# Banked tasks moved within the attention steps, and the feed-forward loop written as a hardware loop, in a streaming encoder kernel

## The chip, the cores and the metric

The kernel runs on one core of a Trainium2 chip. The measure is the device time of one execution in microseconds (us). Before the change three executions took 1497.76, 1499.27 and 1502.91 us; the median is 1499.27.

The core has TensorE (PE, matrix products; PEld is its loading of weights), VectorE (DVE), ScalarE (ACT), GpSimd (POOL) and SyncE (SP, which here issues the transfers). Each runs a program of its own, in order; they meet at semaphores, which one instruction raises when it is done and another waits for.

## The reference, cut to what matters

One layer of a chunked audio-style encoder, for 1024 new frames of one stream and 32 frames of another that has 256 earlier frames in a cache. Everything is fp32, with a model width of 1024.

```python
u = rmsnorm(h, g_attn)
z = u @ w_in                      # q, k, v of both groups and the forget logits
# group A, "forgetting": 8 heads x 64, causal, cache of 256 rows
s = q @ k.T * ATTN_SCALE + (c[q] - c[k])         # c = cumsum(log_sigmoid(f + b_forget))
oa = softmax(where(k <= q, s, NEG_INF)) @ v
# group B, "window": 8 query heads, 2 kv heads x 64, own chunk of 64 and the 2 before
s = q @ k.T * ATTN_SCALE + bias[t5_bucket(k - q)]
m = max(s.max(-1), sink); e = exp(s - m)
ob = e / (e.sum(-1) + exp(sink - m)) @ v
h = h + concat(rmsnorm(oa, g_out_a), rmsnorm(ob, g_out_b)) @ w_out
u = rmsnorm(h, g_ffn)
h = h + (silu(u @ w_gate) * (u @ w_up)) @ w_down      # 1024 -> 2816 -> 1024
y = rmsnorm(h, g_final)                               # also returned: new k, v, logf, window buffers
```

## The kernel before

**Tiles and precision.** The 1056 tokens are nine tiles (eight of 128 and one of 32), or three chunks of 384, 384 and 288 tokens. Every product of fp32 matrices is three matmuls (L526 to L528, `product`): each operand is split into a high part, rounded to fp32r, and a low part, the rest. ScalarE makes high parts (names in `_hi`, and `ph`), VectorE or GpSimd the low ones (`_lo`, `pl`).

**Stretches.** Norm and transposes come first (0 to 50 us), then the forget gates, masks and first projections (to 105). Next are the window steps `w`, s = 0 to 19 (to 238), a lead-in of nine x steps, -9 to -1 (to 284), and the forgetting steps `x`, v = 0 to 61 (to 565). Output projection and residual follow (to 706), the feed-forward part (to 1472) and the last norm and stores. The projections of `w_in` aren't a stretch: they are cut into steps of three matmuls and laid between the attention work as filling (`FILL_W`, `FILL_X`; `project` places them, `fill` issues them; a step has 384 or 288 columns).

**A step.** A window step s has the scores of its first block of keys (L647), then of its second block if it has one, and the values of step s - 1. `minima` forms negated scores for the row minima (the negated softmax maxima) of step s + 2 of the window group (kind `mw`, L632), and for a segment of the forgetting group (`mx`, L685). A `task` is a transpose or a cast through a bank: `otw` and `otx` turn a unit's outputs back (L605), `amw` and `amx` turn the row offsets that `minima` left (L605 too; ScalarE copies them out at L1055 and L1059 as `am_w` and `am_x`), `fk`, `fv` and `fc` turn projected keys, values and the cached keys of the forgetting group (L540, L578), copied out at L1061 among others. Scores need `am_w` or `am_x` of their own unit.

**Banks.** PSUM has eight banks. Tasks take bank 4 or 5 in turn; `minima` takes both. Who held a bank before is kept in `held`, and `bank_waits` makes from it the waits: for ScalarE's copies (`ev_act`), for VectorE's work on task banks (`ev_dve`), or for VectorE's reductions of those scores (`w_ttr`, `x_ttr`, L1476). Window scores use 2 and 3, projections 0 and 1.

**What sets the order.** `make_schedule` writes a table, PLAN, from a place to a list of items. A place is a step and a part of it, as `("w", s, 3)`. Each engine runs through the same steps and calls `items("w", s, part)` between its own pieces: ScalarE its exponentials (L1101, L1102 for the window, L1129 and L1130 for the forgetting group), VectorE its additions of the bias. SyncE loads weights and stores new rows of keys and values behind the places of their tasks.

```python
                items("w", s, 0)
                window_scores(WB0[s])
                items("w", s, 1)          # minima of s + 2
                items("w", s, 2)          # first half of the filling
                window_scores(WB0[s] + 1)
                items("w", s, 3)          # otw, amw, a turned task, the other half
                window_values(s - 1)
```

**Feed-forward.** The 2816 hidden columns are eleven groups q of 256. For each, `gate_up(q)` has 12 products of eight steps, and `down(q - 1)` has 24 products of two steps each, in banks 6 and 7 in turn: 16 of 384 columns and eight of 288. VectorE adds each to `outs` (L1682, and L1686 for the last 32 columns); the addition waits for `d_mm`, the product, and the next product in a bank waits for `d_y`, the addition. ScalarE does SiLU (L1289) and the high parts, VectorE the product (L1667). The middle loop, q = 1 to 8, has four passes of two groups each and is unrolled when the program is written: every semaphore value in it is a constant.

## Time and profile before

| | |
|---|---|
| median of three executions | 1499.27 us |
| profiled execution, its own time | 1497.76 us |
| span of its trace | 1496.0 us |
| granted TensorE clock, mean | 0.976 |
| TensorE busy | 1410.3 us (94%) |
| VectorE, ScalarE, GpSimd busy | 579.4, 477.5, 214.1 us |
| instructions in the trace | 22497 |
| instruction fetches, two queues | 72 and 31 packets, 1.18 and 0.25 MB |

The profile is of one execution, and its times are measured from the first instruction, so its span (1496.0) is a little less than that execution's own time (1497.76). Busy times of engines overlap. A row of a timeline gives the start of an instruction, how long it took, and in brackets how long the engine had been idle and what it then waited for. A row of the waits view gives engine, what was waited with and for, the total of idle time, how often, and the longest one.

### The profile page before, as it was taken

To read this page: it belongs to the slowest core of one execution; us is meant where nothing else is said; L and a number is where in the kernel's file an instruction comes from. 1 tells how busy PE (TensorE), PEld (TensorE's weight loads), DVE (VectorE), ACT (ScalarE), POOL (GpSimd) and SP (SyncE) were. 2 spreads that over 40 slices of the span, in tenths; PEclk is the share of its full clock that TensorE was granted. 3 is DMA by queue.
4 is the path that set the end of the run, shared out by engine and by line. 5 is a ranking of instruction groups with operands and counts; after the bars stand their busy time and mean duration, and the time that the engine had idled before them with its cause. 6 is when DMAs were issued, how large, how long until landed. Compare 5 with 4: busy or idle time off the path is not lost.

```text
span 1496.0 us, 22497 instructions
## 1 busy us (share of the span) xinstructions
PE 1410.3 (94%) x9041; PEld 1303.2 (87%) x9041; DVE 579.4 (39%) x1374; ACT 477.5 (32%) x1044; POOL 214.1 (14%) x317
## 2 busy tenths in 40 slices
PE   5989987999999887999999999999999999999996
PEld 3878876877888756887999999999999999999996
DVE  6235542323232334444325242433333342425155
ACT  6336552354545473433321212021211112111103
POOL 2125542253524250000000000000000000000000
PEclk9999999999999898999999999999999999999998
DMA  7621113111212043112221111111111202020002
GB/s 193 111 60 30 34 44 98 44 47 41 90 41 73 23 135 124 43 40 64 85 79 38 54 43 43 43 43 43 43 43 42 61 25 71 15 73 30 12 1 116
DMA packets 104687, 87.34 MB, mean 58 GB/s; under 512 B 14336, under 2 KB 95328, under 8 KB 104072
## 3 DMA queue, kind: packets, MB, share of 16 engines
q1 hardware_dynamic: 104584, 85.91, 19.9%
q8 instruction: 72, 1.18, 0.3%
q14 instruction: 31, 0.25, 0.1%
HBM read 71.10 MB, written 14.89 MB: 57 GB/s over the span
## 4 chain that ended last, share of the span: by engine, by line
PE 87%; DVE 4%; ACT 3%; issue 3%; DMA 2%; POOL 1%; SPq 0%; DVEq 0%; ACTq 0%
PE ps L526 27%; PE ps L527 25%; PE ps L528 25%; PE ps L719 2%; PE ps L846 2%; DVE ps L1476 1%; PE ps L685 1%; DMA out<-outb 1%; PE ps L647 1%; DMA out<-raw 1%; PE ps L731 1%; PE ps L605 1%; ACT sp_x L1130 1%; ACT ph_x L1129 1%; DVE sp_w L1488 1%
## 5 line engine op out<-in xcount | busy, mean ns | idle before, releaser
L1682 DVE TENSOR_TENSOR outs<-outs,ps 128x384 f32<-128x384 f32 (+1 forms) x264 | 134.6, 510 | 108.7 <-PE ps L528 108.7
L1667 DVE TENSOR_TENSOR gu<-ps,sg 128x384 f32<-128x384 f32 (+1 forms) x66 | 34.6, 525 | 238.1 <-PE ps L528 238.1
L1834 POOL TENSOR_TENSOR pl_x<-sp_x,ph_x 128x512 fp32r<-128x512 f32 (+5 forms) x120 | 102.2, 866 | 149.4 <-ACT sp_x L1130 147.8
L1295 ACT ACTIVATE h_hi<-gu 128x384 fp32r<-128x384 f32 (+1 forms) x66 | 32.9, 498 | 222.7 <-DVE gu L1667 222.7
L1129 ACT ACTIVATE ph_x<-ps,negc 128x512 fp32r<-128x512 f32 (+5 forms) x120 | 63.1, 526 | 83.9 <-PE ps L731 83.9
L526 PE MATMUL ps<-f_hi,ff0hi 128*128 128x384 f32 (+1 forms) x264 | 85.7, 325 | 0.0
L526 PE MATMUL ps<-f_hi,ff3hi 128*128 128x384 f32 (+1 forms) x264 | 85.6, 324 | 0.0
L526 PE MATMUL ps<-f_hi,ff1hi 128*128 128x384 f32 (+1 forms) x264 | 85.6, 324 | 0.0
L526 PE MATMUL ps<-f_hi,ff2hi 128*128 128x384 f32 (+1 forms) x264 | 85.6, 324 | 0.0
L1289 ACT ACTIVATE sg<-ps 128x384 f32<-128x384 f32 (+1 forms) x66 | 30.5, 465 | 171.7 <-PE ps L528 171.7
L527 PE MATMUL ps<-f_lo,ff0hi 128*128 128x384 f32 (+1 forms) x264 | 85.2, 323 | 0.0
L527 PE MATMUL ps<-f_lo,ff1hi 128*128 128x384 f32 (+1 forms) x264 | 85.2, 323 | 0.0
L527 PE MATMUL ps<-f_lo,ff2hi 128*128 128x384 f32 (+1 forms) x264 | 85.2, 323 | 0.0
L527 PE MATMUL ps<-f_lo,ff3hi 128*128 128x384 f32 (+1 forms) x264 | 85.2, 323 | 0.0
L528 PE MATMUL ps<-f_hi,ff0lo 128*128 128x384 f32 (+1 forms) x264 | 85.1, 322 | 0.0
L528 PE MATMUL ps<-f_hi,ff1lo 128*128 128x384 f32 (+1 forms) x264 | 85.1, 322 | 0.0
L528 PE MATMUL ps<-f_hi,ff2lo 128*128 128x384 f32 (+1 forms) x264 | 85.1, 322 | 0.0
L528 PE MATMUL ps<-f_hi,ff3lo 128*128 128x384 f32 (+1 forms) x264 | 85.1, 322 | 0.0
L526 PE MATMUL ps<-h_hi,ff4hi 128*128 128x384 f32 (+1 forms) x240 | 82.1, 342 | 0.6 <-DVE outs L1686 0.5
L526 PE MATMUL ps<-h_hi,ff5hi 128*128 128x384 f32 (+1 forms) x240 | 78.3, 326 | 0.0
L527 PE MATMUL ps<-h_lo,ff5hi 128*128 128x384 f32 (+1 forms) x240 | 77.5, 323 | 0.0
L527 PE MATMUL ps<-h_lo,ff4hi 128*128 128x384 f32 (+1 forms) x240 | 77.4, 322 | 0.0
(290 smaller groups left out, 3799.5 us busy)
## 6 DMA issues: line engine op xcount, KB each, us to landing
raw<-in_w_gate SPq DMA_DIRECT2D x22, 512.0 KB, 5.2
raw<-in_w_up SPq DMA_DIRECT2D x22, 512.0 KB, 5.0
raw<-in_w_down SPq DMA_DIRECT2D x22, 512.0 KB, 4.0
raw<-in_w_in SPq DMA_DIRECT2D x14, 512.0 KB, 3.9
cb<-c_scratch SPq DMA_DIRECT2D x4, 1312.0 KB, 6.6
xt<-in_x_prompt SPq DMA_DIRECT2D x8, 512.0 KB, 4.3
out<-outb SPq DMA_DIRECT2D x16, 256.0 KB, 2.4
raw<-in_w_out SPq DMA_DIRECT2D x8, 512.0 KB, 3.5
```

Source lines behind the costliest of these rows:

```text
L526: pe.matmul(out, wh, xh, start=start, stop=False)
L527: pe.matmul(out, wh, xl, start=False, stop=False)
L528: return pe.matmul(out, wl, xh, start=False, stop=stop)
L605: mm = pe.transpose(ps[0:m, b, (2 * kv + x) * P:(2 * kv + x + 1) * P], ot_w[kv][:, x * m:(x + 1) * m], ident[:])
L719: pe.matmul(ps[0:rows, b + h, 0:n], keys[i % 2][hs, k0:k0 + rows], queries[i % 2][hs, q], start=(part == 0), stop=False)
L846: mm = pe.transpose(ps[:, banks[j], k * m:(k + 1) * m], src[0:m, (4 * j + k) * P:(4 * j + k + 1) * P], ident[0:m, 0:m])
L1129: act.activation(ph_x[2 * (v % 2) + h][0:rows, 0:n], ps[0:rows, b + h, 0:n], ACT.Exp, bias=decay, scale=-1.0)
L1289: act.activation(sg[c][:, 0:n], bank(c, n), ACT.Silu).then_inc(S["g_sg"], 1)
L1295: act.activation(h_hi[par][:, f, c0:c0 + n], gu[(f + c) % 2][:, 0:n], ACT.Copy).then_inc(S["g_hi"], 1)
L1667: dve.tensor_tensor(gu[(f + c) % 2][:, 0:n], bank(3 + c, n), sg[c][:, 0:n], ALU.mult)\
L1682: add = dve.tensor_tensor(y, y, bank(6 + o % 2, whole * P).rearrange("p (t m) -> p t m", t=whole), ALU.add)
L1834: pool.tensor_tensor(pl_x[at][0:rows, 0:n], sp_x[at][0:rows, 0:n], ph_x[at][0:rows, 0:n].bitcast(F32), ALU.subtract).then_inc(S["x_pl"], 1)
```

## The change

**Places.** In `make_schedule`, the tasks of a window step (`otw`, `amw`, a turned `fk`) go to part 0, which every engine now runs behind its work on the first block of keys instead of ahead of it. Behind them stand the first half of the filling and then the minima (part 1), then the second block, then the other half (part 2) and the values. In an x step the tasks stand behind the scores as well, then half of the filling, the minima, and the other half; in the lead-in all of the filling precedes the minima.

**Loop.** The middle loop of the feed-forward part becomes `Fori` on TensorE, ScalarE, VectorE and SyncE: its body is there once and is run four times, with the group q counted in a register, so that the semaphore values in it are computed from a register. GpSimd has no part in it.

The diff, cut to its core (TensorE's loops stand for those of ScalarE and VectorE, which change in the same way):

```diff
--- before.py
+++ after.py
@@ make_schedule
-    def turned(place):
+    def turned(step, before):
 
         i, kind, t0, count = pending[0]
         x = 3 * w_fox(i, 0 if kind == "fk" else 2) + (t0 + count - 1) // 3
-        if x in done and done[x][:2] != place[:2]:
-            task(place, kind, i, t0, count)
+        if x in done and done[x][:2] != step and before:
+            task((*step, 0), kind, i, t0, count)
...
     for s in range(NWU + 2):
+        if s >= 2:
+            task(("w", s, 0), "otw", s - 2)
+        if s + 1 < NWU:
+            task(("w", s, 0), "amw", s + 1)
+        if pending:
+            turned(("w", s), True)
+        project(("w", s, 1), FILL_W[s] // 2)
         if s + 2 < NWU:
             minima(("w", s, 1), "mw", s + 2)
-        project(("w", s, 2), FILL_W[s] // 2)
-        if s >= 2:
-            task(("w", s, 3), "otw", s - 2)
-        if s + 1 < NWU:
-            task(("w", s, 3), "amw", s + 1)
-        if pending:
-            turned(("w", s, 3))
-        project(("w", s, 3), FILL_W[s] - FILL_W[s] // 2)
+        project(("w", s, 2), FILL_W[s] - FILL_W[s] // 2)
...
     for v in range(-LEAD, NX + 2):
+        if v >= 2:
+            c = {5: 0, 13: 1, 1: 2}.get(j)
+            if c is not None:
+                for h in range(2):
+                    task(("x", v, 0), "otx", (v - 2) // NFU, c, h)
...
+        if pending and turned(("x", v), True) and not pending:
+            task(("x", v, 0), "fc", pairs_keyed[0])
+            pairs_keyed[0] += 1
+        if j == NFU - 4 and v < NX - NFU:
+            task(("x", v, 0), "amx", i + 1, 0)
+        if j == 5 and 0 <= v < NX:
+            task(("x", v, 0), "amx", i, 2)
+        n = FILL_X.get(v, 0)
+        project(("x", v, 1), n // 2 if v >= 0 else n)
         if seg_at(v):
             minima(("x", v, 1), "mx", *seg_at(v))
-        project(("x", v, 2), FILL_X.get(v, 0))
-        if v >= 2 and j in (1, 5, 13):
-            for h in range(2):
-                task(("x", v, 3), "otx", (v - 2) // NFU, {5: 0, 13: 1, 1: 2}[j], h)
-        if pending and turned(("x", v, 3)) and not pending:
-            task(("x", v, 3), "fc", keyed)
-            keyed += 1
-        if j == NFU - 4 and v < NX - NFU:
-            task(("x", v, 3), "amx", i + 1, 0)
-        if j == 5 and 0 <= v < NX:
-            task(("x", v, 3), "amx", i, 2)
+        if v >= 0:
+            project(("x", v, 2), n - n // 2)
@@ TensorE, window and x steps
             for s in range(NWU + 2):
-                items("w", s, 0)
                 if s < NWU:
                     window_scores(WB0[s])
+                items("w", s, 0)
                 items("w", s, 1)
-                items("w", s, 2)
                 if s < NWU and WB0[s + 1] - WB0[s] == 2:
                     window_scores(WB0[s] + 1)
-                items("w", s, 3)
+                items("w", s, 2)
@@ TensorE; ScalarE, VectorE and SyncE alike
-            for i in range((FFQ - 3) // 2):
+            with pe.Fori(0, (FFQ - 3) // 2) as i:
                 for half in range(2):
                     gate_up(2 * i + 1 + half)
                     down(2 * i + half, half)
```

Three places show what this does to the programs. Line numbers of the kernel after are larger or smaller by a few. The first is ScalarE in window step s = 10, one of those with two blocks of keys: `ph_w` are the exponentials and their rounding, `small` the sinks, and `am_w` the offsets copied out of their bank. Before:

```order
L1101 ACTIVATE ph_w_71<-sp_w_85 128x256 [waits w_add,w_pv]
L1102 ACTIVATE sp_w_85<-sp_w_85 128x256
L1101 ACTIVATE ph_w_72<-sp_w_86 128x256 [waits w_add]
L1102 ACTIVATE sp_w_86<-sp_w_86 128x256
L1101 ACTIVATE ph_w_73<-sp_w_87 128x256 [waits w_add,w_pv]
L1102 ACTIVATE sp_w_87<-sp_w_87 128x256
L1101 ACTIVATE ph_w_74<-sp_w_88 128x256 [waits w_add]
L1102 ACTIVATE sp_w_88<-sp_w_88 128x256
L1109 ACTIVATE small<-small 128x4 [waits ev_dve,w_tm]
L1055 ACTIVATE am_w_167<-ps 128x256 [waits w_s,g_pe]
```

After:

```order
L1103 ACTIVATE ph_w_71<-sp_w_85 128x256 [waits w_add,w_pv]
L1104 ACTIVATE sp_w_85<-sp_w_85 128x256
L1103 ACTIVATE ph_w_72<-sp_w_86 128x256 [waits w_add]
L1104 ACTIVATE sp_w_86<-sp_w_86 128x256
L1057 ACTIVATE am_w_167<-ps 128x256 [waits w_s,g_pe]
L1103 ACTIVATE ph_w_73<-sp_w_87 128x256 [waits w_add,w_pv]
L1104 ACTIVATE sp_w_87<-sp_w_87 128x256
L1103 ACTIVATE ph_w_74<-sp_w_88 128x256 [waits w_add]
L1104 ACTIVATE sp_w_88<-sp_w_88 128x256
L1111 ACTIVATE small<-small 128x4 [waits ev_dve,w_tm]
```

The copy of the offsets has moved from behind all eight rows of exponentials to behind the first four.

The second is TensorE in step x 21, behind the last product of its scores: L694 adds the mask to the minima, `kvt` and `cache_k` are turned keys, and `u_hi` with `cw1hi` is filling. Before, with the turned keys (not shown) behind four steps of filling:

```order
L731 MATMUL ps<-am_x_153,minus 128x512 x2
L685 MATMUL ps<-k_hi_141,q_hi_139 128x128 [waits ev_act,pr_act]
L685 MATMUL ps<-k_hi_141,q_hi_139 128x128
L694 MATMUL ps<-mask_l_51,mask_r_53 128x128 x2
L694 MATMUL ps<-mask_l_52,mask_r_54 128x128 x2
L526 MATMUL ps<-u_hi,cw1hi 128x384 [waits pr_dve,pr_act,cw_lo]
L527 MATMUL ps<-u_lo,cw1hi 128x384
L528 MATMUL ps<-u_hi,cw1lo 128x384
```

After:

```order
L735 MATMUL ps<-am_x_153,minus 128x512 x2
L544 MATMUL ps<-ident,kvt 32x128 [waits pr_act,ev_act]
L582 MATMUL ps<-ident,cache_k 128x128 [waits ck_in,ev_act]
L582 MATMUL ps<-ident,cache_k 128x128
L530 MATMUL ps<-u_hi,cw1hi 128x384 [waits pr_dve,pr_act,cw_lo]
L531 MATMUL ps<-u_lo,cw1hi 128x384
L532 MATMUL ps<-u_hi,cw1lo 128x384
L530 MATMUL ps<-u_hi,cw1hi 128x384
L531 MATMUL ps<-u_lo,cw1hi 128x384
L532 MATMUL ps<-u_hi,cw1lo 128x384
L689 MATMUL ps<-k_hi_141,q_hi_139 128x128 [waits ev_act,ev_dve,pr_act]
L689 MATMUL ps<-k_hi_141,q_hi_139 128x128
```

The turned keys and two steps of filling have come ahead of the minima, whose first row now waits for their bank with `ev_act` and `ev_dve`.

The third is VectorE in the feed-forward part, at the additions of a down product; `outs` is the sum. Before:

```order
L1682 TENSOR_TENSOR outs<-outs,ps 128x3x128 [waits d_y,d_mm] x16
L1682 TENSOR_TENSOR outs<-outs,ps 128x2x128 [waits d_y,d_mm]
L1686 TENSOR_TENSOR outs<-outs,ps 128x32
L1682 TENSOR_TENSOR outs<-outs,ps 128x2x128 [waits d_y,d_mm]
L1686 TENSOR_TENSOR outs<-outs,ps 128x32
```

After, inside the loop:

```order
L1677 REGISTER_ALU [waits d_mm]
L1680 TENSOR_TENSOR outs<-outs,ps 128x3x128 [waits d_y]
L1677 REGISTER_ALU [waits d_mm]
L1680 TENSOR_TENSOR outs<-outs,ps 128x2x128 [waits d_y]
L1684 TENSOR_TENSOR outs<-outs,ps 128x32
L1677 REGISTER_ALU [waits d_mm]
L1680 TENSOR_TENSOR outs<-outs,ps 128x2x128 [waits d_y]
L1684 TENSOR_TENSOR outs<-outs,ps 128x32
```

The wait for the product, `d_mm`, has gone from the addition to a register instruction ahead of it; the wait for `d_y` has stayed. Each of the four engines has a branch at the loop's end; TensorE's body is about 935 rows, VectorE's 212, ScalarE's 80 and SyncE's 34.

## Rows read from the trace of the kernel before

**Rows 1.** The page: span and busy time of each engine.
```profile
span 1496.0 us, 22497 instructions
...
PE 1410.3 (94%) x9041; PEld 1303.2 (87%) x9041; DVE 579.4 (39%) x1374; ACT 477.5 (32%) x1044; POOL 214.1 (14%) x317
```

**Rows 2.** Busy by stretch: its us, PE, PEld, DVE, ACT, POOL, clock, DMA share, GB/s.
```profile
706.00:1472.00 766.00, 765.35 (x4711) 760.35 (x4711) 285.41 (x546) 126.58 (x197) 0.00 (x0) 1.00 0.15 44
```

**Rows 3.** Waits of TensorE, 108 to 238 us: line, releaser, total, times, longest.
```profile
PE ps L605 <- DVE small L1476: 5.7, 10, 1.1
PE ps L540 <- DVE og_w L1444: 2.6, 3, 1.0
```

**Rows 4.** Timeline of TensorE in a window step: start, length, instruction, idle before.
```profile
187.74 0.39 PE L647 MATMUL ps<-qw_hi,ks_hi 64*128 64x256 f32 x2
...
188.32 0.40 PE L632 MATMUL ps<-ks_hi,qw_hi 64*128 64x256 f32 x4
...
191.06 0.66 PE L605 MATMUL ps<-ident,ot_w 128*128 128x128 f32 x4 [0.56 <-DVE small L1476]
...
194.49 0.39 PE L647 MATMUL ps<-qw_hi,ks_hi 64*128 64x256 f32 x2
```

**Rows 5.** Timeline of ScalarE in the same step.
```profile
187.85 0.38 ACT L1117 ACTIVATE ot_w<-ps 128x256 f32<-128x256 f32 x1 [0.27 <-PE ps L528]
...
189.10 0.42 ACT L1101 ACTIVATE ph_w<-sp_w 128x256 fp32r<-128x256 f32 x1 [0.87 <-DVE sp_w L1488]
...
190.04 0.40 ACT L1102 ACTIVATE sp_w<-sp_w 128x256 f32<-128x256 f32 x1
...
193.55 0.36 ACT L1055 ACTIVATE am_w<-ps 128x256 fp32r<-128x256 f32 x1
```

**Rows 6.** Timeline of ScalarE: one weight split.
```profile
231.03 1.05 ACT L963 ACTIVATE cw1hi<-raw 128x1024 fp32r<-128x1024 f32 x1
```

**Rows 7.** Waits of TensorE, 238 to 284 us.
```profile
PE ps L685 <- DVE vw_lo L1416: 6.2, 1, 6.2
...
PE ps L685 <- issue: 1.5, 2, 0.7
...
PE ps L685 <- DVE k_lo L1422: 1.0, 1, 1.0
```

**Rows 8.** Timeline of ScalarE, steps x 11 and x 21.
```profile
331.01 0.37 ACT L1129 ACTIVATE ph_x<-ps,negc 128x128 fp32r<-128x128 f32 x1 [2.22 <-PE ps L731]
...
385.27 0.69 ACT L1129 ACTIVATE ph_x<-ps,negc 128x512 fp32r<-128x512 f32 x1 [2.41 <-PE ps L731]
...
388.03 0.39 ACT L1061 ACTIVATE k_hi<-ps 128x256 fp32r<-128x256 f32 x1
```

**Rows 9.** Timeline of VectorE in step x 21.
```profile
388.44 0.42 DVE L1422 TENSOR_TENSOR k_lo<-ps,k_hi 128x256 fp32r<-128x256 f32 x1 [1.05 <-ACT k_hi L1061]
```

**Rows 10.** Timeline of TensorE, down products of 288 columns.
```profile
881.64 0.38 PE L526 MATMUL ps<-h_hi,ff4hi 128*128 128x288 f32 x1
...
882.51 0.30 PE L526 MATMUL ps<-h_hi,ff4hi 128*128 128x288 f32 x1
```

**Rows 11.** Timeline of VectorE, their additions.
```profile
881.84 0.42 DVE L1682 TENSOR_TENSOR outs<-outs,ps 128x256 f32<-128x256 f32 x1 [0.28 <-PE ps L528]
...
882.18 0.18 DVE L1686 TENSOR_TENSOR outs<-outs,ps 128x32 f32<-128x32 f32 x1
```

**Rows 12.** Timeline of VectorE, an addition of 384 columns.
```profile
871.97 0.56 DVE L1682 TENSOR_TENSOR outs<-outs,ps 128x384 f32<-128x384 f32 x1 [0.50 <-PE ps L528]
```

**Rows 13.** Timeline of VectorE, two instructions in series through a semaphore.
```profile
234.16 0.16 DVE L1437 TENSOR_TENSOR small<-ps,small 128x4 f32<-128x4 f32 x1 [2.53 <-PE ps L605]
234.36 0.18 DVE L1440 RECIPROCAL small<-small 128x4 f32<-128x4 f32 x1
```

**Rows 14.** DMA issues on the page: sizes and time to landing.
```profile
cache_k<-in_cache_fox_k SPq DMA_DIRECT2D x4, 128.0 KB, 2.3
...
out<-outb SPq DMA_DIRECT2D x10, 16.0 KB, 1.4
```

## The prediction for the kernel after

> **What bounds the kernel now.** I read the page first, then busy time by stretch, then TensorE's waits by stretch, then timelines around them. The page has TensorE busy for 1410.3 of 1496.0 us and no other engine over 39% [rows 1], so a change counts only by what it adds to TensorE's own work or to its waits. The reader is to see two kinds of stretch. The feed-forward stretch, 706 to 1472 us, has TensorE busy 765.35 of 766 us [rows 2]: half of the program, with nothing to gain and much that could be lost. In the window stretch the waits view shows 8.3 us in 13 waits, all of them at transposes (L605, L540) behind VectorE's minima or its scaling of outputs [rows 3]. Where the decays arrive, just before the forgetting steps, it has 8.7 us at L685, the minima [rows 7]. The change has two halves: tasks and minima move within each w and x step, and the feed-forward loop becomes a loop of the hardware on four engines. The matmuls are the same in number and shape, so TensorE's work stays and only waits change. Times below are of the profiled execution: span 1496.0, its own time 1497.76, that is 1.8 outside the span; the median shown is 1499.27, 1.5 above it.
>
> **Window steps.** Take the step that starts at T = 187.74 [rows 4]. Before, TensorE does scores (0.58), minima two units ahead, half of the projection steps, second scores, and then waits 0.56 at L605, because VectorE's four passes over the minima hold the bank. The whole step is 6.75 (187.74 to 194.49). That wait goes: the transposes now follow the first scores, and the minima before them are half a step old. Their other need is ScalarE's copy of the outputs, done 0.49 after T [rows 5], so they start at once.
>
> What is late next is the minima. They need both banks, and one holds the transposed offsets that ScalarE must copy out (L1055). In ScalarE's order that copy now stands behind the four exponentials of the first block. Those start at T + 1.36, and the last (190.04, 0.40 long) ends at T + 2.7; the copy takes 0.36 [rows 5]. So the minima start at about T + 3.1. TensorE gets there at: scores 0.58, transposes 0.66 and a short pair, together T + 1.3, and two projection steps, six matmuls of 384 columns. Six of 288 take 0.87 [rows 10] with one stall of 0.08 in them, so six of 384 take 1.05. That is T + 2.3: a wait of 0.8 where there was one of about 0.6. Sixteen steps have minima (s = 0 to 15). By their kind: two without output transposes, 1.2 each; seven like the one above, 0.8 each (5.6); the short unit of 32 queries, 0.2; three with three projection steps ahead, 0.3 each (0.9); and s = 13 to 15, where a transpose of keys must wait for the scaling of the outputs queued behind the bias addition on VectorE, 1.3 each (3.9). Sum 13.0.
>
> To this comes what is queued on ScalarE ahead of its copy of the outputs. Now that the transposes follow right behind, a chunk copy or a weight split (1.05) [rows 6] in the second half of a step makes them late, where before they had a whole half step of slack. A split falls there ahead of s = 5, 9 and 14, and moves the chain copy, exponentials, offsets copy, minima by about 1.0 each; five plain chunk copies cost 0.2 each. That is 4.0. Window steps: 13.0 + 4.0 - 8.3 = +8.7 us. Bounds: if no lateness adds up, +4; if each of the five costs a full copy and split slips by its 1.05 and more, +13.
>
> **Forgetting steps.** Ahead of them, the projection steps now precede the minima and fill their waits: of the 6.2 at L685 five steps cover 2.6, and the 1.5 and 1.0 go wholly [rows 7]. That is -5.1. On the other side stand tasks that now come right behind the scores with minima after them in the same step. ScalarE empties their bank only after its four exponentials: in step x 21 those start at 385.27, the cache keys' copy is at 388.03, and VectorE's subtraction ends at 388.86 [rows 8, 9]. Had the minima stood behind them, TensorE, there after scores, three transposes and two projection steps at about 386.6, would wait 2.2. This occurs at x 0, 21 and 36: 2.3 + 2.2 + 2.2 = 6.7. At x 11, 26 and 41 the exponentials have 128 columns and last 0.25 each in a row (0.37 the first) [rows 8], so the copy of am_x is out some 1.9 after the scores, against 1.0 to 1.6 for TensorE: 0.9 + 0.4 + 0.4 = 1.7. Output transposes in x 13 to 50 gain here and lose there, and I put them at nothing, within 1.5 either way. Forgetting steps: +3.3, between 0 and +7.
>
> **The loop: waits on registers.** Each of the 24 additions of a down product waits for d_mm. Before, the addition itself carries that wait; now a register instruction carries it, and the addition follows it in VectorE's order, so something is done between the product's end and the addition's start. Whether TensorE sees it depends on the slack of a bank. For 288 columns the addition starts 0.20 after the product ends (881.64, 881.84) and its second part ends at 882.36 [rows 11], and the same bank's next product starts at 882.51 after an observed hitch of 0.08 in every second product [rows 10]. There is no slack: what is added to the chain is added to each pair of products. For 384 columns the addition takes 0.56 of a pair-wise cycle of 1.05 [rows 12], which leaves 0.29 less a hand-over, about 0.2. No row shows a register instruction. The nearest is two short instructions in series through a semaphore, 0.20 apart [rows 13]; below, nothing. I take 0.10, as a register instruction touches no data. Four pairs of 288 columns, eight loop passes of a down product: 32 x 0.10 = +3.2 us, between 0 and 6.4; the 384-column products lose nothing. SiLU, its product and the weight splits get such waits too, behind banks with over 3 us of slack, and the DMAs of the loop have a slot's whole time ahead.
>
> **The loop: its branches.** Three are taken backwards. VectorE, ScalarE and SP sit idle at theirs and hide them. TensorE has no idle time, only what is queued ahead of its branch. From below nothing; from above, a fetch priced like the loads here, 1.4 for 16 KB and 2.3 for 128 KB [rows 14], 4.2 to 6.9 for three. I take 1.0 in all, near the lower end, since TensorE's stream has no gap anywhere in 766 us though it too must be fetched [rows 2]. The Trainium skill (Runtime: NRT & Kernel Launch, Instruction fetch mechanics) speaks against the change here: a taken branch to a place outside the resident pages stalls until the page is fetched, which would make this term the upper one. The same skill's Advanced Engine Details and Errata (Engine Queue Depths) gives TensorE a queue of 64, which would hide such a fetch and make it zero. No row here decides between them.
>
> **The sum.** 8.7 + 3.3 + 3.2 + 1.0 = 16.2, so a span of 1512 and a time of 1514; next to the median of before this is +15, or 1.0%.
>
> **The rivals.**
> First, the one on the other side: the copy of the offsets is out before TensorE reaches the minima in window steps. Then the 8.3 us of waits go and only those at s = 13 to 15 (3.9) return: -4.4 there, +3.3 and 0 to 3 of the others, and the time is 1498 to 1500, not slower. It speaks for it that 0.8 is a small margin in a step of 6.75; against, that the exponentials stand ahead of the copy in the order itself. It decides from the point where exponentials and copy end within 2.3 of the step's start. 1 in 10.
> Second, branches are not hidden: three fetches of 2.3, the time is 1514 - 1.0 + 6.9 = 1520. For it, the size of TensorE's loop, over 900 instructions shown with their weight loads on top; against, the queue. By the skill's page on instruction fetch this is how it goes. 2 in 10.
> Third, the register wait is dear: at 0.30 a time the 288-column pairs cost 9.6 and the 64 pairs of 384 columns cost 0.1 each, 6.4, together 16 for the 3.2, and the time is 1527. For it, no row excludes it; against, that twice the 0.20 of a real instruction is much. 1 in 10.
> Fourth, the moves gain outright, as the projection steps fill more waits than I found: below 1495. 1 in 20.
>
> **How the numbers follow.** My forecast has 55 in 100, with a range of its own of 1507 to 1519. Time 1514; the range of 8 in 10 is 1501 to 1526, from just above the first rival to just short of the third. A difference under 0.3%, 4.5 us, can't be told from none. Slower by more than that: forecast, second and third rival and part of the first, 0.85. Within: most of the first rival and the forecast's lower edge, 0.09. Faster: 0.06.
>
> **What would show it.** In the window stretch the waits at L605 for minima must be gone, and waits of the minima (L632) for am_w must stand in their place, some 0.8 each. At x 0, 21 and 36 the minima wait 2 us for k_lo. In the loop each addition starts 0.3 and not 0.2 after its product, and the 288-column pairs take about 1.78 instead of 1.68. At the three turns of the loop a gap on TensorE of over 1 us would bear out the second rival. I am wrong if TensorE's waits in the window stretch shrink, or if the 706 to 1472 stretch is no longer than before.

## The result, and the profile after

The kernel after took 1542.87 us (median of four executions, 1539.42 to 1546.77) next to 1499.41 of the kernel before; the ratio is 1.029, with a 95% interval of 1.025 to 1.032. So it is slower by 43, where 15 had been forecast, and outside the range. The profiled execution took 1547.3, with a span of 1545.5, against 1497.76 and 1496.0 before: 49.5 lie between the two spans that are compared below.

The page after, to be read beside [rows 1]:

```profile
span 1545.5 us, 23325 instructions
...
PE 1439.7 (93%) x9041; PEld 1312.5 (85%) x9041; DVE 579.1 (37%) x1374; ACT 472.9 (31%) x1044; POOL 214.5 (14%) x317
```

The matmuls are the same 9041, and yet TensorE is busy 29.4 us longer: some of the loss is no idle time. (Where products are counted from here on, one is a matmul; a group's down products are the 24 of `down`, of six matmuls each.) Where the loss lies is seen from the start of the first TensorE instruction of each stretch, read from the timelines of both:

| stretch (from its first instruction to that of the next) | before | after | difference | forecast |
|---|---|---|---|---|
| start to first window scores | 104.74 | 105.44 | +0.7 | 0 |
| window steps (to the last scores) | 123.85 | 131.62 | +7.8 | +8.7 |
| lead-in, to the scores of x 0 | 54.24 | 49.79 | -4.4 | -5.1 |
| forgetting steps (to the last scores) | 280.10 | 302.30 | +22.2 | +8.4 |
| output projection and residual | 134.67 | 133.72 | -1.0 | 0 |
| feed-forward part | 774.72 | 798.94 | +24.2 | +4.2 |

Two rows miss, by 14 and by 20, and both lie outside the bounds: lead-in and forgetting steps together measured +17.8 against 0 to 7, the loop +24.2 against at most 13.3 (6.4 for its waits, 6.9 for its branches). So neither is a matter of a value taken within its bounds. Idle time and granted clock of TensorE in three of the stretches (us) show more than one term:

| stretch | idle, before and after | at half clock, before and after |
|---|---|---|
| window steps | 10.1, 15.8 | 6.8, 10.2 |
| lead-in | 10.2, 7.8 | 6.8, 0 |
| forgetting steps | 22.7, 27.0 | 27.3, 37.5 |

At half clock the products of filling start 0.32 apart instead of 0.17, so about half of such time is lost. By this estimate the window steps lose 5.6 by idle time and 1.7 by clock; the lead-in gains 2.4 and 3.4, and loses 1.4 otherwise; the forgetting steps lose 4.3 by idle time, 5.1 by clock, and 12.8 by neither. The trace of experiment 1, with the same order, has the same idle times within 0.2 and the same clock. The prediction has no term for the clock.

**The window steps came near the forecast.** Waits of TensorE from 108 to 246 us:

```profile
PE ps L609 <- ACT ot_w L1119: 8.0, 9, 1.6
PE ps L636 <- ACT am_w L1057: 2.5, 5, 0.6
PE ps L544 <- DVE og_w L1444: 2.5, 3, 0.9
PE ps L597 <- POOL tm_w L1799: 2.2, 1, 2.2
```

The waits behind VectorE's minima [rows 3] are gone. The copy of the offsets in the step that starts at 193.23 (ScalarE, then TensorE's minima):

```profile
195.84 0.36 ACT L1057 ACTIVATE am_w<-ps 128x256 fp32r<-128x256 f32 x1
```

```profile
196.30 0.51 PE L636 MATMUL ps<-ks_hi,qw_hi 64*128 64x256 f32 x4 [0.59 <-ACT am_w L1057]
```

The copy starts 2.61 after the step, the minima 3.07 after it; T + 2.7 and T + 3.1 had been worked out. Over all steps, however, minima waited 2.5 for the copy and not 13.0, and the transposes waited 8.0 for ScalarE's outputs and not 4.0. A step that is late at its transposes isn't late again, or as much, at its minima. All waits of the stretch sum to 16.0 (0.8 of them is "issue"), for 17.0 in the forecast. But before, TensorE was idle for 10.1 in this stretch and not for the 8.3 that the forecast took off, so idle time grew by 5.6; with 1.7 of clock that makes most of the 7.8.

**The lead-in's number was near, its cause in part another.** The 6.2 that the minima waited for vw_lo are gone, where 3.6 had been expected to stay. But transposes now wait for VectorE (TensorE, 237 to 287 us):

```profile
PE ps L544 <- DVE small L1510: 3.3, 3, 1.2
PE ps L603 <- DVE small L1510: 1.5, 1, 1.5
```

So waits fell by 2.4 and not by 5.1. The 6.8 us at half clock are gone too, which gave about 3.4. That the sum came near -5.1 is luck.

**The forgetting steps lost most of their time without waiting.** The minima waits that were forecast at x 0, 21 and 36 are there, 6.0 for a forecast of 6.7 (TensorE, 284 to 592 us):

```profile
PE ps L689 <- DVE k_lo L1422: 6.0, 3, 2.0
```

But 24 steps with no idle time in either trace are longer by 0.29 to 0.43 each, 9.0 in all. Step x 22 is one. A row's start less that of the row above is what an instruction costs. TensorE after:

```profile
408.36 0.39 PE L723 MATMUL ps<-q_hi,k_lo 64*128 64x512 f32 x2
408.59 0.40 PE L735 MATMUL ps<-am_x,minus 64*128 64x512 f32 x2
408.92 0.44 PE L530 MATMUL ps<-u_hi,cw1hi 128*128 128x384 f32 x1
409.20 0.34 PE L531 MATMUL ps<-u_lo,cw1hi 128*128 128x384 f32 x1
...
409.90 0.34 PE L532 MATMUL ps<-u_hi,cw1lo 128*128 128x384 f32 x1
410.17 0.38 PE L689 MATMUL ps<-k_hi,q_hi 64*128 64x256 f32 x2
410.39 0.28 PE L698 MATMUL ps<-mask_l,mask_r 64*128 64x128 bf16 x4
410.61 0.44 PE L530 MATMUL ps<-u_hi,cw1hi 128*128 128x384 f32 x1
410.89 0.34 PE L531 MATMUL ps<-u_lo,cw1hi 128*128 128x384 f32 x1
```

Products of filling follow each other by 0.17, pairs of score products by 0.23. At each change between 64 rows (64*128) and 128 rows (128*128) the next start is 0.10 late, and the one behind it again: 0.33, 0.28, 0.27, 0.22 (from minima to mask, after a change), 0.22 and 0.28. Filling ahead of the minima makes two more such changes per step, each of 0.2 by these starts. The Trainium skill (TensorEngine Tiling (Array Packing), Key Properties) says that a change of tiling mode drains TensorE. The trace agrees: the two starts at each change are late.

**A stall can be paid a second time, in clock.** Behind the wait of 1.97 at x 0, the granted clock was halved for ten microseconds. The minima and a product of filling, and TensorE's busy time by stretch (stretch, us, PE busy with its instructions, PEclk, DMA share, GB/s):

```profile
291.57 0.69 PE L689 MATMUL ps<-k_hi,q_hi 64*128 64x384 f32 x2 [1.97 <-DVE k_lo L1422]
...
292.91 0.52 PE L531 MATMUL ps<-u_lo,cw0hi 128*128 128x384 f32 x1
```

```profile
291.50:296.50 5.00, 4.93 (x24) 0.50 0.10 30
296.50:301.50 5.00, 5.00 (x15) 0.52 0.00 0
301.50:306.00 4.50, 4.50 (x36) 1.00 0.00 0
```

The product takes 0.69, and those behind it 0.52 where they took 0.34: 1.2 for 2.4 GHz. Steps x 0 and x 1 became 3.9 and 3.3 longer, of which only 2.4 was waiting. Behind the like waits at x 21 and 36 the clock stayed. It also fell with shorter new waits ahead: x 14 and 15 became 1.1 and 2.3 longer with 6.9 us at half clock and no more idle time than before, behind a new wait of 0.69 in x 13, while x 16, which had 6.8 us of it before, has none after and is 2.4 shorter. Why it falls at one place and not at another isn't shown.

**The loop's turns cost 20.2.** TensorE at the first turn, and at the second:

```profile
912.09 0.29 PE L532 MATMUL ps<-h_hi,ff5lo 128*128 128x288 f32 x1
915.05 0.44 PE L530 MATMUL ps<-f_hi,ff0hi 128*128 128x384 f32 x1 [2.67 <-DVE ff3lo L1352]
...
916.26 0.52 PE L532 MATMUL ps<-f_hi,ff0lo 128*128 128x384 f32 x1
...
1061.57 0.44 PE L530 MATMUL ps<-f_hi,ff0hi 128*128 128x384 f32 x1 [3.20 <-DVE ff4lo L1352]
...
1065.87 0.69 PE L531 MATMUL ps<-f_lo,ff0hi 128*128 128x384 f32 x1 [1.52 <-issue]
```

TensorE stops for 2.67, 3.20 and 3.01 at the three turns, and two of them have a second stop of 1.52 and 0.71 in the first products behind it. The view names VectorE's splits as what was waited for, but ff3lo and ff4lo aren't what these products need. In the 3.5 us around the first stop the instruction queue moves one packet, and behind it the clock is halved as well (transfers from 911 to 914.5; then busy by stretch, PE, PEld, DVE, ACT, POOL, clock, DMA share, GB/s):

```profile
q8 instruction: 1, 0.02, 1.7%
```

```profile
916.00:918.50 2.50, 2.50 (x9) 2.10 (x8) 0.43 (x1) 0.00 (x0) 0.00 (x0) 0.50 1.00 281
```

From the first down product ahead of a turn to the 73rd gate product behind it, the three turns cost 4.6, 7.6 and 8.0, when the 0.49 of the down products (below) is taken off each. The stops named above are 11.1 of these 20.2; the other 9.1 stand in products behind them, while the clock is halved for 3.4, 6.8 and 10.2 us.

**The waits on registers** are the other 4.0: with no turn behind them, a group's down products take 24.20 to 24.30 in place of 23.72, from the first of them to the next gate product, mostly 0.49 more, eight times. An addition now starts 0.29 behind the end of its product, where it started 0.20 behind it. Of the 0.49, some 0.09 stand at each of the four pairs of 288 columns, and 0.12 to 0.15 once, at the third of the 24, the first that waits for an addition.

### The profile page after: what moved, and what is told of

It is laid out like the page before. It is cut to its first block, busy times and chain, and to the rows that moved or that the text cites. A ratio compares the mean times of both kernels' runs of the same rounds, so it can differ in the third digit from the quotient of the medians.

```text
span 1545.5 us, 23325 instructions
## 1 busy us (share of the span) xinstructions
PE 1439.7 (93%) x9041; PEld 1312.5 (85%) x9041; DVE 579.1 (37%) x1374; ACT 472.9 (31%) x1044; POOL 214.5 (14%) x317
## 4 chain that ended last, share of the span: by engine, by line
PE 86%; ACT 5%; DVE 4%; issue 3%; DMA 1%; POOL 1%; SPq 0%; DVEq 0%; ACTq 0%
PE ps L530 27%; PE ps L531 25%; PE ps L532 25%; PE ps L723 2%; PE ps L848 2%; PE ps L689 1%; ACT sp_x L1132 1%; PE ps L735 1%; DMA out<-outb 1%; DVE ps L1476 1%; PE ps L636 1%; DMA out<-raw 1%; ACT ph_w L1103 1%; PE ps L651 1%; DVE raw L1723 0%
## 5 line engine op out<-in xcount | busy, mean ns | idle before, releaser
L530 PE MATMUL ps<-f_hi,ff0hi 128*128 128x384 f32 (+1 forms) x264 | 89.3, 338 | 8.9 <-DVE ff4lo L1352 6.2
L531 PE MATMUL ps<-f_lo,ff0hi 128*128 128x384 f32 (+1 forms) x264 | 88.8, 336 | 2.2 <-issue 2.2
L532 PE MATMUL ps<-f_hi,ff0lo 128*128 128x384 f32 (+1 forms) x264 | 88.2, 334 | 0.0
L530 PE MATMUL ps<-u_hi,cw1hi 128*128 128x384 f32 (+1 forms) x216 | 78.4, 363 | 0.0
L530 PE MATMUL ps<-u_hi,cw0hi 128*128 128x384 f32 (+1 forms) x216 | 78.2, 362 | 0.0
```

The source lines that it names most:

```text
L530: pe.matmul(out, wh, xh, start=start, stop=False)
L531: pe.matmul(out, wh, xl, start=False, stop=False)
L532: return pe.matmul(out, wl, xh, start=False, stop=stop)
```

## Experiments

**1. The order alone.** The kernel after, with these four lines undone (TensorE's shown):

```diff
-            with pe.Fori(0, (FFQ - 3) // 2) as i:
+            for i in range((FFQ - 3) // 2):
```

> The kernel after, with the feed-forward loop unrolled again on all four engines; tasks, fillings and minima stay where the change put them. Theory: the two halves of the change add up, and the stages of the trace after (the feed-forward products start 25.3 us later than before, and last 24.2 us longer) are each due to one half. Then this is 1499.4 + 25 = 1524 to 1525 against before. Rival: part of the 25 us comes from the loop, for instance through fetches of the longer or shorter program ahead of it; then it is below 1515.

Measured: 1523.27 (1522.84 to 1523.38), ratio 1.016 (1.014 to 1.018). In its trace the feed-forward part starts at 723.05 and takes as long as before, within 0.1. The stretches of the table up to there are the order's.

**2. The loop alone.** The kernel before, with the four loops as in the diff.

> The kernel before, with the feed-forward loop as a hardware loop on TensorE, ScalarE, VectorE and SyncE and nothing moved. If the halves add up: 1499.4 + 24 = 1523 to 1524, of which 8 down products lose about 0.5 each (4.0) and three turns of the loop 4.6 to 8.0 each (20.2). Rival: the turns are dear only because the moves left weights late; then about 1504.

Measured: 1524.88, ratio 1.016 (1.014 to 1.019). The turns cost 8.0, 8.2 and 4.6 here, a group's down products 0.49. By stretches the halves add up within 0.8: 25.5 up to the feed-forward part in the first trace, 24.8 in it here. The medians don't as closely: 23.9 and 25.5 over the kernel before make 49.4, and 43.5 was measured for both.

**3. TensorE's loop alone**, and **4. the other three alone.**

> The kernel before, with the hardware loop on TensorE alone; the other three engines stay unrolled, with constant waits. Theory A: the turns cost what TensorE's own next instructions take to arrive, so they are all here (4.6 to 8.0 each), and the 0.5 of each down product, which is VectorE's register wait, is gone: 1499.4 + 20 = 1519 to 1520. Theory B: the turns are VectorE's or SyncE's (weights late behind their branch): then TensorE's loop is free and the time is 1500. If TensorE's own register waits cost too, the down products stay longer than 23.88 here.

> The kernel before, with the hardware loop on ScalarE, VectorE and SyncE, and TensorE unrolled. Theory A: only the register waits ahead of VectorE's additions are seen, 8 x 0.49 = 3.9, so 1503.3, and no gap on TensorE at 886, 1026 and 1167 us. Theory B: the turns are here: 1520 or more.

Measured: 1521.60 with TensorE's loop (ratio 1.015, 1.013 to 1.017), 1504.27 with the others (1.003, 1.001 to 1.005). The turns are TensorE's own: 5.9 each in the first, with down products of the old length, and no stop at all from 790 to 1430 us in the second, whose down products take 0.5 longer. A part of the +22 of the third run isn't the loop's: in its trace the feed-forward part starts at 703.84, 6.2 later than before, with the same program up to there. The ten traces of programs that are alike up to there have that start between 697.5 and 703.8, so a difference of that size ahead of it is chance. Most of it is in the first 105 us; among the ten the window steps differ by 0.1, the lead-in by 2.1 and the forgetting steps by 1.6. The first turn of the third run, on TensorE:

```profile
894.93 0.68 PE L526 MATMUL ps<-f_hi,ff0hi 128*128 128x384 f32 x1 [2.67 <-DVE ff3lo L1352]
...
899.45 0.34 PE L528 MATMUL ps<-f_hi,ff0lo 128*128 128x384 f32 x1 [1.60 <-issue]
```

Here too stand a first stop and, eight products on, a second one, now called "issue". The second fell into full transfers of weights: a DMA share of 0.95 and 243 GB/s from 897.5 to 899.3 us.

**5. The changes of rows alone.** The kernel before, with

```diff
+        n = FILL_X.get(v, 0)
+        if v >= 0:
+            project(("x", v, 1), n // 2)
         if seg_at(v):
             minima(("x", v, 1), "mx", *seg_at(v))
-        project(("x", v, 2), FILL_X.get(v, 0))
+        project(("x", v, 2), n - n // 2 if v >= 0 else n)
...
+                weights_lo("x", v, 1)
```

The last line has VectorE make low parts of weights behind the part that is now filled too.

> The kernel before, with one edit: in the 39 forgetting steps that have both filling and minima, the first half of the filling stands ahead of the minima instead of behind them. Nothing else moves, the loop is unrolled. The matmuls are the same; what is new is two changes more per step between products over 64 rows (scores, minima) and over 128 rows (filling, values). Theory: each change costs 0.2, as the starts in step x 22 of the kernel after show (0.27, 0.28, 0.33 in place of 0.17 and 0.23), so 39 x 0.40 = 15.6 and the time is 1515, with no new waits in the view of waits. Rival: the 0.4 per step of the kernel after belongs to the moved tasks and copies; then 1500.

Measured: 1506.38 (1504.51 to 1509.28), ratio 1.0048 (1.0036 to 1.0061): +7.8, half of what was expected. By step, 34 of the 39 are 0.27 to 0.73 longer, mostly 0.40, and three (x 14, 29, 44) aren't, since their scores of 32 columns had a slow change to the minima before as well. That is about 13. But x 16 and x 31 became 3.3 and 2.6 shorter. Their minima wait for vw_lo, and half of the filling now stands ahead of them, but it covers the smaller part: idle time there fell from 1.87 to 0.61 and from 0.95 to 0.58. The larger part is clock: 6.8 and 6.7 us of these two steps were at half clock before, and none here. Theory holds in its size per change; what was missed is a gain beside it.

**6 and 7. Probes of changes and turns**, behind TensorE's last instruction. In the second a wait stands ahead of each turn:

```diff
+            for body, passes in ((48, 4), (192, 4), (480, 3), (960, 3)):
+                with pe.Fori(0, passes) as i:
+                    full(body - 7)
+                    full(1).then_inc(S["probe"], 1)
+                    pe.wait_ge(S["probe"], done + 1 + i)
+                    full(6)
```

> The kernel before, with work for TensorE added behind its last instruction, which nobody waits for and whose results go to a free bank: 48 products of 128 rows and 384 columns; 8 pairs over 64 rows; 8 times 6 products and a pair; 48 products; then four hardware loops of 48 (4 passes), 192 (4), 480 (3) and 960 products (3), with no semaphore and no register in them and no transfer beside them. The time means nothing; the starts do. Changes of rows: each of the 16 in the mixed part costs 0.2 if theory holds, so the mixed part is 3.2 longer than 48 products and 8 pairs apart. Turns: if a turn costs because the loop's first instructions have to be fetched again, the loop of 48 products has no gap (or a small one), and the one of 960 has 2.6 to 3.0 at each turn, as in the runs before. Rival: the gap is a fixed price of a branch; then all four loops show the same gap. The second stall (1.2 to 2.9) some eight products after a turn stood beside weight loads at 250 to 280 GB/s: if they cause it, it is short or gone here.

> The first probe again (work behind TensorE's last instruction, time without meaning), with one more instruction per pass of each of the four loops: a wait against a register, seven products ahead of the turn, for the product just before it, as the waits for additions stand in the real loop. Theory: that wait keeps TensorE from taking in the branch early, so the loops of 480 and 960 products now show a gap of 2 to 3 less the 1.0 of six products at each turn, that is 1.5 to 3; without transfers beside it there is no second stall of 1 to 3 some products later. If the gap goes with the loop's size, the loop of 48 has none. Rival: the gaps of the real loop come from what the loop contains (its register waits), not from the fetch: then 48 and 960 are alike.

The mixed part in the first, six products and a pair, over and over:

```profile
1496.86 1.66 PE L963 MATMUL ps<-ff3hi,ff2hi 64*128 64x384 f32 x16
1498.45 1.32 PE L957 MATMUL ps<-ff3hi,ff2hi 128*128 128x384 f32 x6
1499.70 0.44 PE L963 MATMUL ps<-ff3hi,ff2hi 64*128 64x384 f32 x2
1500.07 1.32 PE L957 MATMUL ps<-ff3hi,ff2hi 128*128 128x384 f32 x6
```

A round is 1.62. Without changes it would be 1.21: six products by 0.173 (a pass of 480 takes 83.2), and a pair by 0.17 (eight in a row take 1.59, with a change behind them). So a change of rows costs 0.2. In the loops of both probes TensorE stops for more than 0.1 nowhere but at the two turns of the loop of 960, in the first and in the second:

```profile
2115.69 4.61 PE L957 MATMUL ps<-ff3hi,ff2hi 128*128 128x384 f32 x25 [0.85 <-issue]
...
2282.79 17.43 PE L957 MATMUL ps<-ff3hi,ff2hi 128*128 128x384 f32 x99 [0.43 <-issue]
```

```profile
2123.15 17.08 PE L957 MATMUL ps<-ff3hi,ff2hi 128*128 128x384 f32 x88 [2.69 <-issue]
...
2294.26 5.99 PE L957 MATMUL ps<-ff3hi,ff2hi 128*128 128x384 f32 x24 [2.55 <-issue]
```

Loops of 48, 192 and 480 products turn without a stop, wait or not (the wait itself makes a pass of any of them 0.35 longer). So both expectations missed a part: 2.6 to 3.0 had been expected of the loop of 960 without a wait, and a gap of the loop of 480 with one. The loop of 960 stops for 0.85 and 0.43 where TensorE could take in the branch early, and for 2.69 and 2.55 where a wait ahead of it kept it from that. With the six products behind that wait (1.0) this makes 3.6 to 3.7 from the end of the wait to the loop's first product, and 3.0 less than that, on average, where nothing waits. The transfers of instructions, of 16 KB each, bear out a fetch: in the second probe three fall into the first of the three passes of 480 products and none into the other two, and eight or nine into each pass of 960.

The Trainium skill (Runtime: NRT & Kernel Launch, Instruction fetch mechanics) says that a taken branch to a place outside the current window of two pages waits until its page is fetched. The loop of 960 agrees with that; the loop of 480, with its weight loads 960 instructions and so nearly four of the pages of 256 that it names, had no stop, and here the measurement decides. The Trainium skill (Advanced Engine Details and Errata, Engine Queue Depths) gives TensorE a queue of 64 instructions. By an estimate from it that is 32 products with their weight loads; the 3.0 us that were hidden here are some 17 products of 0.173.

**8. One turn instead of three.** TensorE's loop in two passes of four groups.

> The kernel before, with the hardware loop on TensorE alone, in two passes of four groups instead of four of two, so that there is one turn instead of three. If the price belongs to the turn: a third of that of the run with four passes, 5.9 to 8, and 1505 to 1507. If a longer body makes a turn dearer, or if register values cost at every wait: above 1510.

Measured: 1506.52, ratio 1.0048 (1.0033 to 1.0062). The one turn costs 7.6, 2.70 at it, 2.94 eight products later, and the rest while the clock is halved for 3.4 us. The price belongs to the turn.

**9. The turn put elsewhere.** TensorE's loop in four passes, with its body turned round:

```diff
+            gate_up(1)
+            with pe.Fori(0, (FFQ - 3) // 2) as i:
+                for half in range(2):
+                    down(2 * i + half, half)
+                    gate_up(2 * i + 2 + half)
...
```

> The kernel before, with the hardware loop on TensorE alone, four passes and three turns as in the run with TensorE's loop (+22), but with its body turned round: down, gate and up, down, gate and up, so that a turn stands behind 144 and more products whose waits were over long ago, and not behind the last addition's wait with six products after it. Theory: a turn costs what the fetch of the loop's first instructions takes beyond the work that TensorE has already taken in when it meets the branch; as in the first probe, where nothing waited and no turn had a gap, the turns are then hidden but for 0 to 1 each: 1499 to 1503. Rival: a turn in this kernel is 5.9 wherever it stands: 1517.

Measured: 1503.43, ratio 1.0029 (1.0018 to 1.0039). One of three alike:

```profile
935.83 0.44 PE L526 MATMUL ps<-h_hi,ff4hi 128*128 128x384 f32 x1 [1.29 <-issue]
```

A turn now costs 1.4 to 1.5 instead of 5.9, more than the 0 to 1 each that was expected. Work whose waits are over hides most of a fetch; the six products behind the last addition's wait didn't. There is no second stop, and the clock stays at 1.00.

**10 and 11. What makes the second stop.** The second probe with loads of 512 KB at the turns, then a single loop of 960 with the loads a microsecond later.

> The second probe (work behind TensorE's last instruction, time without meaning), with loops of 48 products in 2 passes, 480 in 5 and 960 in 5, each with the wait ahead of its turns, and with three loads of 512 KB issued some seven products ahead of the first and the third turn of the loops of 480 and 960; the second and fourth turns have no transfer beside them. Theory: the second stall of 1.2 to 2.9, some eight products after a turn of the real loop, comes from transfers that the next piece of the program has to share the DMA engines with: here the first and third turn of the 960 have a stall behind the turn's own, or a longer one, and the second and fourth have 2.5 to 2.7 and nothing behind; the 480 have none at any turn. Rival: the second stall comes from what the real loop holds, and all four turns of the 960 look alike.

> One loop of 960 products in seven passes, with the wait ahead of its turns (work behind TensorE's last instruction, time without meaning), and three loads of 512 KB at four of its six turns, later than in the probe before: asked for at the last product ahead of the first and the sixth turn, and at the first product behind the second and the fourth. The third and the fifth have none. Theory (transfers beside the fetch of the second piece make the second stall): behind the first four of these turns products stop a second time, or a pass is 1 to 3 longer. Rival (the probe before showed the whole part of the transfers, 0.4 to 1.0 in the gap of the turn itself): all passes are equal but for the gaps at the turns, and what makes the second stall stays open.

The first of them, at the four turns of the loop of 960, with loads at the first and third:

```profile
2136.45 4.01 PE L957 MATMUL ps<-ff3hi,ff2hi 128*128 128x384 f32 x14 [3.28 <-issue]
...
2307.29 12.92 PE L957 MATMUL ps<-ff3hi,ff2hi 128*128 128x384 f32 x64 [2.27 <-issue]
...
2478.49 2.01 PE L957 MATMUL ps<-ff3hi,ff2hi 128*128 128x384 f32 x6 [2.63 <-issue]
...
2649.32 11.01 PE L957 MATMUL ps<-ff3hi,ff2hi 128*128 128x384 f32 x53 [2.27 <-issue]
```

With loads the stop is 3.28 and 2.63, without 2.27 twice; there is no second one, and the loop of 480 has none at all. The other, at its first, third (quiet) and sixth turn:

```profile
1689.66 0.94 PE L957 MATMUL ps<-ff3hi,ff2hi 128*128 128x384 f32 x4 [2.37 <-issue]
...
1695.21 5.01 PE L957 MATMUL ps<-ff3hi,ff2hi 128*128 128x384 f32 x19 [4.62 <-issue]
...
2039.01 1.00 PE L957 MATMUL ps<-ff3hi,ff2hi 128*128 128x384 f32 x4 [2.26 <-issue]
...
2042.25 18.03 PE L957 MATMUL ps<-ff3hi,ff2hi 128*128 128x384 f32 x91 [2.24 <-issue]
...
2561.20 0.96 PE L957 MATMUL ps<-ff3hi,ff2hi 128*128 128x384 f32 x4 [2.72 <-issue]
...
2566.34 13.87 PE L957 MATMUL ps<-ff3hi,ff2hi 128*128 128x384 f32 x63 [4.18 <-issue]
```

All six turns have a second stop here, four products on, also the two quiet ones (2.24 and 1.74). The instruction queue moved two packets there (2036 to 2043 us).

With loads asked for at the last product ahead of the turn the second stop was 4.62 and 4.18; with loads a product behind it, 1.56 and 2.15, as in quiet. So both expectations fall in part: the second stop needs no transfers of data, it is the fetch of the next piece. In the trace every one of these twelve stops ends 2.2 to 2.9 after a transfer of 16 KB of instructions started. That of the second piece starts 0.5 to 0.6 behind the first product after the turn in the four turns that were quiet or whose loads came later, and 2.9 and 2.6 behind it in the two whose loads were asked for ahead. The loads delay it, and that about doubles the stop. The kernel after agrees: 0.54, 1.86 and 1.78 at its three turns, with no second stop at the first. Quiet first stops vary as well here, 2.26 and 2.82, so that of the probe before only the 3.28 stands out. Why the second stop comes after four products in this loop, after eight in experiment 3 and not at all in the second probe would follow from where in a piece of 16 KB (1.18 MB in 72 packets on the page before) the loop begins. That was argued and not varied on purpose.

**12. Minima first again.** The order alone (experiment 1), with the filling behind the minima in the forgetting steps that have no task in front.

> The order of the kernel after, unrolled (1523.3), with one edit: in forgetting steps that have no task in front, the minima stand straight behind the scores again and all of the filling behind them. Theory: the 24 steps that became 0.29 to 0.43 longer without any wait (9.0 in all) fall back to their old length, and a few others with them: 1511 to 1514. Rival: they were longer through something else: 1523.

Measured: 1513.69 (1513.05 to 1515.71), ratio 1.010 (1.009 to 1.012), 9.6 less than experiment 1. Of the 24 steps, the 22 without a task in front fell back by 0.2 to 0.4 each, 8.1 together; what other steps gained and lost is mostly clock.

**13 to 15. A version from what gained.** Unrolled; in the lead-in, tasks and all of the filling ahead of the minima, as in the kernel after; in the window steps the second half of the filling ahead of the tasks. Then half of the filling ahead of the minima in x 16 and 31 alone. Then, in window steps, the turned keys ahead of the other tasks:

```diff
         project(("w", s, 2), FILL_W[s] // 2)
+        project(("w", s, 3), FILL_W[s] - FILL_W[s] // 2)
+        if pending:
+            turned(("w", s, 3))
         if s >= 2:
             task(("w", s, 3), "otw", s - 2)
         if s + 1 < NWU:
             task(("w", s, 3), "amw", s + 1)
-        if pending:
-            turned(("w", s, 3))
-        project(("w", s, 3), FILL_W[s] - FILL_W[s] // 2)
```

> A version that takes from the change what gained: unrolled loop, forgetting steps from x 0 as before; in the nine lead-in steps the turned tasks and then all of the filling stand ahead of the minima, as in the kernel after (its lead-in is 4.4 shorter); in the window steps the second half of the filling goes ahead of the tasks (it stood behind them), so that it covers the 5.7 at L605 and 2.6 at L540 while the copy of the offsets still has to wait for the second block's exponentials. Theory: -4.4 and -4 to -8, so 1487 to 1491. Rival: the copy of the offsets or of a finished chunk is late for the next scores, and the window steps stay as long as before: 1495.

> The tuned version (1492.4), with half of the filling ahead of the minima in x 16 and x 31 alone, the two steps in which that saved 3.3 and 2.6 in the run that split the filling everywhere, since it covers the wait for vw_lo. Theory: 1486 to 1487. Rival: what was saved there came back in x 46 or later, so 1492.

> The best version so far (1488.1) with the turned keys of a window step put ahead of the outputs' transposes instead of behind the offsets'. They waited 3.8 in three steps for VectorE's scaling of the outputs, which then stands behind them. Theory: up to 3.8 less, 1484 to 1488. Rival: the offsets' transposes now wait for ScalarE's copy of the keys, and the scores after them for am_w: 1490.

Measured: 1492.44, ratio 0.9952 (0.9940 to 0.9965); 1488.11, 0.9925 (0.9911 to 0.9938); 1484.47 (1481.66 to 1488.11), 0.9909 (0.9893 to 0.9924). The last is 0.9% faster than the kernel before and 3.8% faster than the kernel after (1484.47 over 1542.87). The second of the three is 4.3 faster than the first with half of the filling moved in x 16 and 31 alone; its forgetting steps have 0.9 less idle time and 10.2 us less at half clock, so again the clock is the larger part. The last version's window steps take 119.95 and not 123.85 by the measure of the table. Waits of TensorE from 105 to 232 us are down to 4.5:

```profile
PE ps L606 <- ACT outb L1079: 2.4, 2, 2.1
PE ps L645 <- DVE small L1489: 1.5, 1, 1.5
PE ps L645 <- DVE og_w L1457: 0.6, 1, 0.6
```

## Why the prediction was wrong

**Window steps**: +7.8 for 8.7. The chain copy, exponentials, minima was right to 0.1 in the step that was worked out. The step that failed is to add up waits over steps: 13.0 and 4.0 were forecast for two waits, and 2.5 and 8.0 were measured. That the sum came near is in part luck: idle time grew by 5.6, and 3.4 us more at half clock, which the prediction doesn't have, brought about 1.7.

**Lead-in**: -4.4 for -5.1, and luck as well: waits fell by 2.4 only, since transposes now wait for VectorE, and the clock gave about 3.4.

**Forgetting steps**: +22.2, where +3.3 stood in the sum on top of the lead-in's -5.1, that is +8.4 with that gain given back as this table counts it; the lead-in alone measured -4.4, so against the 3.3 of the sum (lead-in and steps) stand 17.8. The waits for k_lo were right (6.0 for 6.7). The step that failed was "the matmuls are the same in number and shape, so TensorE's work stays": their neighbours weren't the same. Two more changes of rows a step cost 0.4 in most of 39 steps, shown by experiments 5 and 12 and priced by 6; with what else moved they are most of the 12.8 that neither idle time nor clock explains. The clock was missed too: 10.2 us more at half clock, about 5.1. Rows of before already had the first price. In the step of [rows 4], behind the minima, the first two starts of filling are 0.27 apart and the next 0.18:

```profile
188.65 0.44 PE L526 MATMUL ps<-u_hi,cw0hi 128*128 128x384 f32 x1
188.92 0.34 PE L527 MATMUL ps<-u_lo,cw0hi 128*128 128x384 f32 x1
189.10 0.34 PE L528 MATMUL ps<-u_hi,cw0lo 128*128 128x384 f32 x1
```

**Waits on registers**: 4.0 for 3.2, with the mechanism that was named; 0.09 was measured for the 0.10 taken at each addition. The rest, about 1.1, stands in the products of 384 columns, of which the prediction said that they lose nothing.

**Branches**: 20.2 for 1.0. The step that failed is the choice of the lower end because "TensorE's stream has no gap anywhere". A stream that goes straight on is fetched ahead (TensorE is busy 765.35 of 766 us in [rows 2]); a jump back over 864 products isn't. The second rival had the mechanism, and a fifth of the chance, but even its 6.9 was a third of the cost: it priced one fetch a turn. There were up to two in a row, the second behind weight loads (11.1 for all stops), and a clock halved behind them (9.1).

**The first rival** (gain in the window steps), **the third** (0.30 for a register wait) and **the fourth** didn't occur.

## What to carry to other kernels

On an engine that is never idle, ask of each moved piece what stands beside it: a product over 64 rows between products over 128 rows costs two changes of 0.2 us, however well it fills a wait. Before a long unrolled stream is made a loop, see how long its body is and what stands ahead of its turn: loops of up to 480 products turned free here; one of 864 cost 4.6 to 8.2 a turn behind a blocking wait, and 1.4 to 1.5 behind work that needs none. A wait on TensorE may be paid again at half clock, as at x 0, or may not, as at x 21: look at the granted clock beside the idle time before a difference between two traces is put down to waits.

## What the runs showed of the hardware

- A change between products over 64 and over 128 rows cost TensorE 0.2 us, in the probe as in the kernel.
- A turn of a TensorE loop of 960 products behind a blocking wait stopped it for 2.2 to 2.8 with nothing beside it, and up to 3.3 with loads; a second fetch, right behind, for 1.6 to 2.2, and for 4.2 to 4.6 where loads delayed it. Each stop of the last probe ended 2.2 to 2.9 after a transfer of instructions had started. Loops of up to 480 products had no stop, and in their later passes no such transfers.
- A semaphore wait against a register ahead of a VectorE addition made it start 0.29 behind its product, where a constant wait on the addition itself had 0.20. On TensorE, with waits of the same kind in the down products, nothing was seen (experiment 3).
- After stops of 2 to 3 us TensorE's granted clock was at 0.50 for 3 to 10 us in some places, and in others, behind stops as long, it stayed at 1.00.
